# Modulation units inside an expert loop: summed over partitions by two single-pass matmuls over split parts, with the accumulator in PSUM

## The diff under test

The accumulator of a unit moves from SBUF to PSUM. ScalarE then writes its high part and VectorE its low part (both 128x512 in SBUF) in step 4, and the sum over partitions becomes two float32r matmuls with a float32r column of ones, in place of one float32 matmul. TensorE issues them in step 4 behind `hidden` of the next step, where it issued the sum ahead of `hidden`. VectorE's first accumulation of the next unit waits for the low part, no longer for the matmul. The product of hidden values and gates is written over the hidden values (`wgt = hid`), and so the Gelu of the next step waits until the weights of this step are split.

```diff
-        self.acc = s.sb("mod_acc", [P, self.CW])
+        self.acc = s.ps("mod_acc", [P, self.CW])
         self.ones = s.sb("mod_ones", [P, 1])
+        self.unit_col = s.sb("mod_unit_col", [P, 1], FR)
+        self.total = Parts(s.nc, s.stack, f"{s.name}_mod_total", [P, self.CW])
+        self.col_done, self.high, self.split = s.sem("mod_col_done"), s.sem("mod_high"), s.sem("mod_split")
...
+        act.wait_ge(self.ready, 1)
+        act.activation(self.unit_col[:], self.ones[:], ACT.Copy).then_inc(self.col_done, 1)
...
         if q == 0:
             dve.wait_ge(self.bias_in, unit * 16 + 16)
-            dve.wait_ge(self.summed, unit + 1)
+            dve.wait_ge(self.split, unit + 1)
...
+    def high_part(self, act, unit):
+        act.wait_ge(self.added, unit * KD + (KD + 1))
+        act.wait_ge(self.summed, unit + 1)
+        self.total.write_hi(act, slice(None), self.acc[:]).then_inc(self.high, 1)
+
+    def low_part(self, dve, unit):
+        dve.wait_ge(self.high, unit + 1)
+        self.total.write_lo(dve, slice(None), self.acc[:]).then_inc(self.split, 1)
+
     def sum(self, pe, unit):
-        pe.wait_ge(self.added, unit * KD + (KD + 1))
+
+        pe.wait_ge(self.col_done, 1)
+        pe.wait_ge(self.split, unit + 2)
         pe.wait_ge(self.row_done, unit + 1)
-        pe.matmul(self.ps[0:1, :], self.ones[:], self.acc[:], start=True, stop=True).then_inc(self.summed, 1)
+        pe.matmul(self.ps[0:1, :], self.unit_col[:], self.total.hi[:], start=True, stop=False)
+        pe.matmul(self.ps[0:1, :], self.unit_col[:], self.total.lo[:], start=False, stop=True).then_inc(self.summed, 1)
...
-        wgt = s.sb("wgt", [P, T])
+        wgt = hid
...
                     last = isinstance(n, int) and n == NKEYS - 1
+                    if not last:
+                        hidden(n + 1, u + 1)
                     if m is not None and u == 4:
                         work.sum(pe, unit)
-                    if not last:
-                        hidden(n + 1, u + 1)
                     add_up(n, u, start=isinstance(n, int) and n == 0, stop=last)
...
+                    if m is not None and u == 4:
+                        work.high_part(act, unit)
                     if m is not None and u == 5:
                         work.keep(act, unit, m, col)
...
-                        act.wait_ge(gated, n)
+                        act.wait_ge(w_split, n)
...
                     if m is not None and u < 4:
                         work.add(dve, unit, m, u)
+                    if m is not None and u == 4:
+                        work.low_part(dve, unit)
```

More of the change, by code:

```diff
@@ L318, in begin_vector @@
         dve.sem_inc(self.summed, 1)
+        dve.sem_inc(self.split, 1)
     def begin_act(self, act):
```

## The program it belongs to

```python
# for each of two blocks (DEPTH = 2 layers each), float32, SEQ = 256, D = 1024
mod = silu(c) @ ada_w[l] + ada_b[l]            # a row of 6*D: shift, scale, gate, twice
x = mixer(...)                                  # attention branches, or delta rule / dilated attention
u = layer_norm(x) * (1 + sc_ffn) + sh_ffn
# expert layer (first block only), 128 x 128 experts, 8 heads, 16 experts chosen per head
ue = u_tab[it]
h = gelu(einsum('td,thkd->thk', ut, ue))
w = gates * h
y = einsum('thk,thkd->td', w, v_tab[it])
x = layer_norm(DN_ALPHA * x + g_ffn * y)
```

## Baseline

| | |
|---|---|
| median of three | 4242.46 us (4237.34 to 4247.29) |
| the profiled execution's own time | 4238.88 us |
| its span in the trace | 4237.0 us |
| busy: PE / PE weight load / DVE / ACT | 3434.5 / 2995.3 / 2650.1 / 1804.1 us |
| 806 to 1510 us (expert loop, layer 0), granted clock | 1.00 |
| the same stretch, share of DMA time | 0.71, at 238 GB/s |
| accumulation of modulation rows (L344) in the expert loops | 304 instructions, 749 ns (745 ns the first of a unit) |
| ScalarE's high part of a 128x512 tile (L122) | 628 ns |
| VectorE's low part of a 128x512 tile (L125) | 689 to 691 ns |

### One profiled run, no edit

One profiled execution on the slowest core, in us unless ns is written; L12 is line 12 of the kernel. 1 busy time (PEld: TensorE's weight loads), 2 busy tenths in 40 slices (PEclk: granted clock), 3 DMA queues, 4 the chain that ended last, 5 costly groups with the idle time before them and its releaser, 6 DMA issues. The chain is left out here.

```text
span 4237.0 us, 63766 instructions
## 1 busy us (share of the span) xinstructions
PE 3434.5 (81%) x20020; PEld 2995.3 (71%) x20020; DVE 2650.1 (63%) x5102; ACT 1804.1 (43%) x3292; POOL 80.7 (2%) x66
## 2 busy tenths in 40 slices
PE   4877763899999969778727999999964689795698
PEld 3766653788888859567626888888853579684597
DVE  6764569777777763544588777777544366444465
ACT  2343314755555534333118555555512244343244
POOL 0010000000000000100000000000002100000000
PEclk8988987999999989889869999999976989897899
DMA  6515320377767744134300777776430153550243
GB/s 236 175 28 169 124 90 20 105 238 238 238 238 238 242 154 146 54 115 147 116 25 20 243 238 238 240 241 232 166 104 26 45 191 141 169 188 6 109 159 119
DMA packets 262229, 636.61 MB, mean 150 GB/s; under 512 B 38902, under 2 KB 78338, under 8 KB 255964
## 3 DMA queue, kind: packets, MB, share of 16 engines
q1 hardware_dynamic: 262032, 635.03, 44.1%
q10 hardware_dynamic: 76, 0.08, 0.0%
HBM read 633.89 MB, written 1.15 MB: 150 GB/s over the span
## 5 line engine op out<-in xcount | busy, mean ns | idle before, releaser
L130 PE MATMUL experts_ps_h<-uP_hi,experts_u_hi 128*128 128x256 f32 x2048 | 587.2, 287 | 14.5 <-DVE experts_u_lo L125 14.0
L132 PE MATMUL experts_ps_h<-uP_hi,experts_u_lo 128*128 128x256 f32 x2048 | 581.1, 284 | 0.0
L131 PE MATMUL experts_ps_h<-uP_lo,experts_u_hi 128*128 128x256 f32 x2048 | 581.1, 284 | 0.0
L125 DVE TENSOR_TENSOR experts_u_lo<-u_w,experts_u_hi 128x512 fp32r<-128x512 f32 x512 | 339.9, 689 | 320.1 <-ACT experts_u_hi L122 315.7
L122 ACT ACTIVATE experts_u_hi<-u_w 128x512 fp32r<-128x512 f32 x512 | 310.6, 629 | 504.7 <-DMA u_w<-in_peer_u 391.3
L130 PEld LDWEIGHTS experts_ps_h<-uP_hi,experts_u_hi 128*128 128x128 f32 x2048 | 393.6, 192 | 65.2 <-issue 40.6
L125 DVE TENSOR_TENSOR experts_v_lo<-v_w,experts_v_hi 128x512 fp32r<-128x512 f32 x512 | 353.8, 691 | 103.9 <-ACT experts_v_hi L122 95.9
L130 PE MATMUL expert_y<-experts_v_hi,experts_w_hi 128*128 128x512 f32 x1024 | 402.1, 393 | 3.0 <-DVE experts_w_lo L125 3.0
L131 PE MATMUL expert_y<-experts_v_lo,experts_w_hi 128*128 128x512 f32 x1024 | 401.5, 392 | 0.0
L131 PEld LDWEIGHTS experts_ps_h<-uP_lo,experts_u_hi 128*128 128x128 f32 x2048 | 393.8, 192 | 7.3
L132 PE MATMUL expert_y<-experts_v_hi,experts_w_lo 128*128 128x512 f32 x1024 | 398.3, 389 | 0.0
(11 more groups left out here) (507 smaller groups left out, 7400.5 us busy)
## 6 DMA issues: line engine op xcount, KB each, us to landing
u_w<-in_peer_u SPq DMA_DIRECT2D x256, 512.0 KB, 5.1
v_w<-in_peer_v SPq DMA_DIRECT2D x256, 512.0 KB, 3.9
experts_mod_w<-in_ada_w_all SPq DMA_DIRECT2D x152, 512.0 KB, 4.9
up_w<-in_ffn_w_up SPq DMA_DIRECT2D x44, 1024.0 KB, 6.1
od_in_w<-in_od_w_in SPq DMA_DIRECT2D x36, 1024.0 KB, 5.1
in_w<-in_w_in SPq DMA_DIRECT2D x48, 752.0 KB, 4.5
merge_w_w<-in_w_gate SPq DMA_DIRECT2D x32, 1024.0 KB, 5.1
down_w<-in_ffn_w_down SPq DMA_DIRECT2D x44, 512.0 KB, 3.8
```

The source lines that it names most:

```text
L125: return dve.tensor_tensor(self.lo[at], value, self.hi[at].bitcast(F32), ALU.subtract)
L130: pe.matmul(out, left.hi[left_at], right.hi[right_at], start=start, stop=False, skip_group_check=skip)
L131: pe.matmul(out, left.hi[left_at], right.lo[right_at], start=False, stop=False, skip_group_check=skip)
L132: return pe.matmul(out, left.lo[left_at], right.hi[right_at], start=False, stop=stop, skip_group_check=skip)
```

## Forecast, written ahead of the run

The prediction took TensorE to bound the expert loops. A cheaper sum was to gain 38 x 0.50 = 19 us, less 2 us for ScalarE's later row copy, giving 4225 us, range 4212 to 4238 us.

## Timing with the edit

The edit hardly moved the run time (+0.32%).

The kernel after takes 4256.35 us (median of 11 runs, 4249.83 to 4261.49) against 4242.46 us before (median of 11 runs, 4234.97 to 4251.65): ratio 1.0032, 95% interval 1.0023 to 1.0042. It is slower by 0.32%, about 14 us. The profiled execution has a span of 4254.4 us, and the granted clock in the expert loop of layer 0 is 1.00 as before; over the whole execution it is 0.907, and 0.908 before. So the clock has no part in it.

A forecast was written before the change was run, and what follows sets the result against it.

The forecast's parts named there:

- TensorE bounds the loop: Expert loops: TensorE's matmuls follow at a fixed 0.23 us pace, with little between them but a modulation unit's sum.
- TensorE already waits for the split of `u` in 14 of 20 rounds: Expert loop, one layer before the change: TensorE's waits for the split of `u`, 10.4 us in all.
- A new sum of 0.54 us against an old one of 1.04 us, 19 us gained: Sum on TensorE: two matmuls 0.46 us plus 0.08 us weight change; saves 0.50 us for each of 38 units.
- The added high and low parts fit off the path; the product in place shifts a wait with time to spare; PSUM costs the accumulator nothing: Step 4: parts 0.63 and 0.69 us off path; PSUM 476 against 485 ns; product's wait has over 1 us spare.
- I take 2 us off the gain: ScalarE's row copy: sum comes some 3 us later, next high part of `u` behind the copy; 2 us allowed.
- the rival of 1.0 us a round: Late row copy delays every next `u` split: 19 us loss, 4261 us; slower by over 0.2% had chance 0.06.

## Review

### Why the prediction was wrong

**Main cause, shown.** The forecast was 4225 us, 4212 to 4238 us, and the kernel took 4256.35 us. It became slower because ScalarE's copy of the finished row now waits for a sum that TensorE issues behind 24 matmuls. ScalarE works in order, and the high part of the next `u` stands behind that copy. With the two new matmuls issued ahead of `hidden` again, and everything else of the change kept, the kernel took 4215.83 us, against 4256.35 us for the change as made and 4242.46 us before. With the matmuls left behind `hidden` and only the copy moved to where its sum is long done, which stores each row one unit late, it took 4216.68 us. With the kernel before and nothing but that copy held back until `hidden` had ended, it took 4283.1 us. With the kernel before and its one sum issued behind `hidden`, it took 4278.69 us. They agree: the copy's wait costs 38 to 42 us, and the rest of the change brings 25 us.

**"TensorE bounds the loop": right, but its slack was not worked out.** TensorE was idle little before, yet the split of the next `u` (ScalarE's high part, then VectorE's low part) had little time to spare. Taken as the median over 38 rounds, the high part that the first `hidden` of a round needs began 3.19 us before it in the kernel before, and 1.41 us before it after. 1.41 us is the time that the chain needs (0.66 us to the low part, 0.75 us more to the matmul), so no slack is left. In the kernel before, the slack was 1.8 us.

**"TensorE already waits for the split of `u` in 14 of 20 rounds": misread.** The row tells of 14 waits, and the trace places them in 11 rounds. One of them stands ahead of the first `hidden` of a round, the one behind the row copy; all others but one stand ahead of the third and fourth. So this row said nothing of the slack that the later copy would use up.

**"A new sum of 0.54 us against an old one of 1.04 us, 19 us gained": right in kind, too small.** The new sum takes 0.46 us, and the old one also slowed the first step of `hidden` from 0.11 or 0.12 to 0.22 us. That makes 0.68 us for each of 38 units, 26 us, and with the sum ahead of `hidden` the kernel gained 25 us. The Trainium skill, in "FP8 and Floating Point Precision", section "TensorE Precision Notes", says that true float32 makes four passes through the array. The trace fits that: each of the two new single passes holds TensorE 0.23 us, four of them would be 0.92 us, and the old sum, two records of 512 columns, held it 1.04 us.

**"The added high and low parts fit off the path; the product in place shifts a wait with time to spare; PSUM costs the accumulator nothing": right.** All three are in the kernel of 4215.83 us, where the low part of `u` was waited for 7.2 us in one layer (14 times), less than the 10.4 us of before. The accumulation took 753 ns in PSUM and 749 ns in SBUF.

**"I take 2 us off the gain" for the later row copy: this is the step that failed.** The prediction saw the copy come about 3 us later and saw the high part of `u` behind it, and it even made this its way to a slower kernel, with 1.0 us a round and 4261 us, and gave a slower kernel a chance of 0.06. In its sum it gave it 2 us, 0.05 us a round, without adding up the chain. The runs show some 40 us in its place: with only the copy moved out of the way the kernel took 4216.68 us in place of 4256.35 us. In these two traces that is 0.90 us a round of later starts of `hidden` and 0.21 us of slower second steps behind them. So the rival of 1.0 us a round had mechanism and size nearly right, and the sum of the forecast left it out. The chain is this: `hidden` ends, sum 0.46 us, copy, store issue, high part, low part, `hidden`. Measured from the sum's start in the kernel after it is 3.61 us, where TensorE has 3.2 us of work. It misses by 0.4 us: the first `hidden` of the next round lost 0.41 us on average, in all 38 rounds. What was easiest to miss is that the copy holds ScalarE for longer than its 0.59 us: from its end to the start of the next high part there were 0.86 us (median of 38; 0.82 to 0.96 us in all but two), with the issue of the row's store in them.

**The delay came back two steps later.** The third `hidden` of each round lost another 0.43 us on average (some 30 of 38 rounds over 0.1 us), and the fourth 0.21 us; in the kernel before the first, third and fourth lost 0.04, 0.08 and 0.08 us. Because the high part of `u` was late, ScalarE came late to that of `v`, and VectorE to its low part; SyncE issues its loads in order and waits for that low part. The last low part of `v` ended 2.58 us after the start of the round's first `hidden`, in place of 1.56 us, and the load of the `u` for two steps later was issued 4.89 us after it, in place of 3.85 us. From its issue to the start of the first high part made of it were 5.31 us, and 5.29 us before: the load was as fast as ever, and simply started 1.04 us later. The timeline after shows it (start us, us, queue, line, what); the low part of `v` that lets the first of these go ended at 1062.16 us:

```profile
1062.33 0.33 SPq L109 DMA_DIRECT2D v_w<-in_peer_v  x1
1063.79 0.38 SPq L339 DMA_DIRECT2D experts_mod_w<-in_ada_w_all  x1
1064.46 0.33 SPq L109 DMA_DIRECT2D u_w<-in_peer_u  x1
```

With the copy unblocked these offsets are back to 1.56 and 3.87 us. The Trainium skill, in "Trainium Architecture — The Big Picture", section "Inside one NeuronCore", says that each engine has an instruction stream of its own and that engines meet only through semaphores. The trace agrees: ScalarE's wait of 2.8 us for a row that nobody needed soon was passed on by three engines' waits.

**The account.** The starts of all matmuls in 36 whole rounds, from one unit's sum to the next, add up as follows: -0.58 us for the sum itself (0.46 us in place of 1.04 us), +0.89 us of later starts of `hidden` (1.09 us in place of 0.20 us a round), +0.10 us for the step from the first to the second matmul of `hidden` (slower by 0.1 us behind each such wait, less the one that stood behind the old sum), and +0.06 us over all other steps, each a little longer. That is +0.47 us, and the period grew by 0.47 us. A wait inside `hidden`, for the second half of `u`, has no share: the step into it takes 0.12 us before and after. The loss over both layers, 38 x 0.47 = 18 us, agrees with the two spans (4254.4 less 4237.0 us) and is a little over the difference of the medians, 14 us.

**What the runs leave open.** The 0.86 us behind the copy were not varied. In one round of the kernel after, the copy ended at 1057.32 us, the store was issued from 1057.48 to 1057.69 us, and the next high part began at 1058.17 us; why the last 0.48 us pass is not shown. Nor is it shown why all other steps of TensorE together are 0.06 us a round longer.

### What to carry to other kernels

When a consumer's position in an in-order stream is fixed, moving its producer later moves everything behind the consumer: take the last wait of the moved work, add up the chain from there to the next thing that the busiest engine needs, with the gaps between instructions as measured, and compare it with the work that this engine has meanwhile. If the chain is longer, the difference is paid in every round, and again where a load was issued late because of it. Work whose result is needed much later should be taken up where it can no longer wait, one round later if need be: that alone was worth 40 us to the kernel after, in a run that stores each row one unit late. A version that does so and puts every row in its place was not run; issuing the sum ahead of `hidden` again, which changes no result, gave the same time.

### What the runs showed of the hardware that was not expected

- A float32 matmul with a one-column weight also slowed what came next: the step to the second matmul of `hidden` was 0.22 us behind it and 0.11 us behind single-pass matmuls. At least 0.22 us also stood behind each of some 86 waits over 0.1 us ahead of a `hidden` in the kernel after, against 0.11 us (median) where there was no wait.
- Between the end of a row copy on ScalarE and its next ACTIVATE, with one DMA issue of 0.21 us between, there were 0.86 us (median of 38 in the kernel after).
- ScalarE made a high part of 128x512 from PSUM in 580 ns and from SBUF in 628 ns, but VectorE took about the same whether one of its two inputs lay in PSUM or none: low parts 684 and 689 ns, accumulation 753 (written to PSUM, too) and 749 ns. The Trainium skill, in "VectorE: DVE Perf Modes", section "The TRN2 errata — SBUF-src ops pay a fixed extra latency per instruction", gives fixed terms of 224 and 172 cycles for ScalarE from SBUF and PSUM, 43 ns apart at its 1.2 GHz, and the trace agrees (48 ns). For VectorE it gives 58 and 120 cycles, which would make the PSUM source some 65 ns slower; the trace does not show that, and the measurement decides.
